# A transformer layer's FFN on one core: gate and up projections by one level of Strassen, the down projection as a stage of its own

**Profile.** One profiled execution on the slowest core, in us unless ns is written; L12 is line 12 of the kernel. 1 busy time (PEld: TensorE's weight loads), 2 busy tenths in 40 slices (PEclk: granted clock), 3 DMA queues, 4 the chain that ended last, 5 costly groups with the idle time before them and its releaser, 6 DMA issues. The chain is left out here.

```text
span 3556.0 us, 64277 instructions
## 1 busy us (share of the span) xinstructions
PE 3342.3 (94%) x25969; PEld 2901.4 (82%) x25969; DVE 2049.0 (58%) x3391; ACT 1436.0 (40%) x2774; POOL 424.3 (12%) x653
## 2 busy tenths in 40 slices
PE   7999999977899996999897999999999999999997
PEld 7999989954788885666686997888888889988995
DVE  2655566755345543666687556555555556656755
ACT  1334444444244443666443334323432333343333
POOL 0000000021455642000132000000000000000000
PEclk9999999987899998999998999999999999999999
DMA  7577666741111105333475745343433433644532
GB/s 227 160 229 234 195 196 189 202 143 57 29 36 46 38 27 171 115 127 126 147 218 185 212 138 157 104 138 100 139 98 101 148 119 113 183 145 123 159 104 94
DMA packets 652291, 486.56 MB, mean 137 GB/s; under 512 B 63288, under 2 KB 598055, under 8 KB 651947
## 3 DMA queue, kind: packets, MB, share of 16 engines
q1 hardware_dynamic: 607416, 396.74, 37.9%
q0 software_dynamic: 23376, 65.93, 5.3%
q10 hardware_dynamic: 21216, 19.93, 1.8%
HBM read 397.51 MB, written 86.05 MB: 136 GB/s over the span
## 5 line engine op out<-in xcount | busy, mean ns | idle before, releaser
L1220 PE MATMUL ps_gate_up<-h2T_group_high,w_gate_up_high 128*128 128x384 f32 (+1 forms) x1760 | 627.9, 357 | 2.3 <-DVE w_gate_up_low L1317 2.3
L1221 PE MATMUL ps_gate_up<-h2T_group_low,w_gate_up_high 128*128 128x384 f32 (+1 forms) x1760 | 627.6, 357 | 0.0
L1222 PE MATMUL ps_gate_up<-h2T_group_high,w_gate_up_low 128*128 128x384 f32 (+1 forms) x1760 | 627.5, 357 | 0.0
L1220 PEld LDWEIGHTS ps_gate_up<-h2T_group_high,w_gate_up_high 128*128 128x128 f32 x1760 | 331.2, 188 | 29.9 <-issue 2.4
L1221 PEld LDWEIGHTS ps_gate_up<-h2T_group_low,w_gate_up_high 128*128 128x128 f32 x1760 | 331.2, 188 | 27.5
L1222 PEld LDWEIGHTS ps_gate_up<-h2T_group_high,w_gate_up_low 128*128 128x128 f32 x1760 | 331.2, 188 | 27.4
L1255 ACT ACTIVATE w_gate_up_high<-w_gate_up 128x1024 fp32r<-128x1024 f32 x220 | 233.1, 1059 | 176.4 <-PE ps_gate_up L1222 150.7
L1317 DVE TENSOR_TENSOR w_gate_up_low<-w_gate_up,w_gate_up_high 128x1024 fp32r<-128x1024 f32 x220 | 268.9, 1222 | 51.0 <-ACT w_gate_up_high L1255 50.8
L1323 DVE TENSOR_TENSOR w_down_low<-w_down_ring,w_down_high 128x512 fp32r<-128x512 f32 x220 | 152.2, 692 | 234.3 <-ACT w_down_high L1261 234.1
L433 PE MATMUL ps_feature<-hT_high,w_in_high 128*128 128x384 f32 (+1 forms) x816 | 272.0, 333 | 9.9 <-DVE hT_low L607 8.4
L435 PE MATMUL ps_feature<-hT_high,w_in_low 128*128 128x384 f32 (+1 forms) x816 | 266.9, 327 | 0.0
(11 more groups left out here) (444 smaller groups left out, 6782.0 us busy)
## 6 DMA issues: line engine op xcount, KB each, us to landing
w_gate_up<-in_w_gate SPq DMA_DIRECT2D x110, 512.0 KB, 3.7
w_gate_up<-in_w_up SPq DMA_DIRECT2D x110, 512.0 KB, 3.8
w_down_ring<-in_w_down SPq DMA_DIRECT2D x220, 256.0 KB, 2.7
w_in_ring<-in_w_in SPq DMA_DIRECT2D x84, 512.0 KB, 4.3
w_ada_ring<-in_w_ada SPq DMA_DIRECT2D x48, 512.0 KB, 5.2
early_w_chunk<-in_cache_c_k SPq DMA_DIRECT2D x32, 512.0 KB, 6.8
early_w_chunk<-in_cache_c_v SPq DMA_DIRECT2D x32, 512.0 KB, 5.0
d_convT<-scratch_convT SPq DMA_DIRECT2D x17, 576.0 KB, 4.3
```

Of the source, the lines that this page charges most:

```text
L1220: pe.matmul(out, w_high, h_high, start=(k == 0), stop=False)
L1221: pe.matmul(out, w_high, h_low, start=False, stop=False)
L1222: last = pe.matmul(out, w_low, h_high, start=False, stop=(k == DC - 1))
```

**Starting point.**

| | before |
|---|---|
| device time, median of 3 (lowest to highest) | 3552.53 us (3551.84 to 3553.97) |
| profiled execution: its own time / span of its profile | 3557.62 / 3556.0 us |
| mean granted TensorE clock over the span | 0.971 |
| PE, PE weight load, DVE, ACT, POOL busy | 94%, 82%, 58%, 40%, 12% |
| DMA, mean over the span / highest of the 40 slices | 137 / 234 GB/s |
| gate and up matmuls (L1220 to L1222): number, busy | 5280, 1883.0 us |

**Task.**

```python
x = layer_norm(ALPHA * x + g_m * mix, ln1_g, ln1_b)
h = x * (1 + sc_f) + sh_f                                     # (tokens, 1024)
gconv, new_fbuf = causal_dwconv(h @ w_gate, ffn_c, ffn_conv_w) # 3 taps along the tokens, per channel
f = (silu(gconv) * (h @ w_up)) @ w_down                       # w_gate, w_up: 1024 x 2816; w_down: 2816 x 1024
x = layer_norm(ALPHA * x + g_f * f, ln2_g, ln2_b)             # an output
```

**Modification.** The gate and up projections are computed by one level of Strassen's scheme. The quarters are pairs of channel chunks (c and c + 11), halves of the 1024 features and halves of a piece of tokens. A unit is one channel pair of one of the two projections over one piece; it takes 7 products of 4 x 3 matmuls with 368 or 360 columns, in place of 8 products. There are 3 pieces of 736, 720 and 720 tokens, 11 pairs and 2 projections: 66 units. GpSimd makes the sums of weight quarters and of input quarters, and also the product of up and SiLU; ScalarE and VectorE split seven operands for every unit, and VectorE adds the seven products out of PSUM into the four quarters of the result. Two of the products are accumulated by TensorE on top of an earlier one in the same bank.

The gated rows go to DRAM (`hidden`), and a new stage behind a barrier does the down projection: groups of 4, 4, 4, 3 and 2 tiles, and in every step both the weight and the hidden chunk are loaded into rings of 6, split and multiplied as before. `stage_mix_out` no longer makes or stores `h2T_low`; the three masks that only `build_constants` wrote are dropped.

```diff
 def stage_mix_out(...):
-            def low_of_h(n, slot, uses):              # GpSimd, for every tile
-                pool.tensor_tensor(flat(hT_low), flat(hT), flat(hT_high).bitcast(F32), ALU.subtract
-                                   ).then_inc(s["low_ready"], 1)
-                act.activation(flat(hT_high, slot), flat(hT, slot), ACT.Identity).then_inc(s["high_ready"], 1)
-                sp.dma_start(S["h2T_low"][...], hT_low[:, slot]).then_inc(low_stored[slot], 16)
-def stage_ffn(nc, K, IN, OUT, S):
+def stage_ffn_up(nc, K, IN, S, last_raw):
+    PIECES = ((0, 368), (736, 360), (1456, 360))
+    PAIRS = FC // 2
+    PER = 2 * PAIRS
+    UNITS = len(PIECES) * PER
+    PRODUCTS, HALF_K = 7, DC // 2
+    M5, M2, M3, M4, M1, M6, M7 = range(PRODUCTS)
+    LOW_OF = {M5: 1, M2: 1, M3: 2, M4: 2, M1: 3, M6: 4, M7: 4}
+    BANK_OF = {M5: 0, M2: 1, M3: 2, M4: 3, M1: 4, M6: 2, M7: 3}
+            def load_x(p):                                             # SyncE
+                if p:
+                    sp.wait_ge(s["x_low_ready"], PRODUCTS * p)
+                for k in (1, 0):
+                    sp.dma_start(x_raw[:, ks, 0:2 * n], S["h2T"][...]).then_inc(s["x_loaded"], 16)
+            load_w(0)
+            load_x(0)
+            load_w(1)
+            sum_ends(0)                                                # GpSimd, before its loop
+            x_difference(0, M3)
+            x_difference(0, M4)
+            sum_diagonal(0)
+            x_add(0, M6)
+            x_add(0, M7)
+            x_diagonal(0)
+            sum_differences(0)
+            for u in range(UNITS):
+                if is_up(u) and last_piece(g):
+                    sample_rows(g, u)
+                if ahead:
+                    sum_ends(u + 1)
+                if not is_up(u):
+                    if g:
+                        gate_hidden(g - 1)
+                    history(g)
+                if ahead:
+                    sum_diagonal(u + 1)
+                    sum_differences(u + 1)
...
+            for u in range(UNITS):                                     # TensorE
+                for i in range(PRODUCTS):
+                    pe.wait_ge(s["low_ready"], 4 * u + LOW_OF[i])
+                    if u % PER == 0:
+                        pe.wait_ge(s["x_low_ready"], PRODUCTS * p + i + 1)
...
+                    if i == M6:
+                        pe.wait_ge(s["added"], 6 * u + 1)
+                    if i == M7:
+                        pe.wait_ge(s["added"], 6 * u + 2)
+                    out = ps[:, BANK_OF[i], 0:n]
+                    for k in range(HALF_K):
+                        pe.matmul(out, w_high[:, i, cols], x_high[:, i, k, 0:n], start=(k == 0 and i not in (M6, M7)), ...)
+                        pe.matmul(out, w_high[:, i, cols], x_low[:, i, k, 0:n], ...)
+                        last = pe.matmul(out, w_low[:, i, cols], x_high[:, i, k, 0:n], ...)
+            for u in range(UNITS):                                     # VectorE
+                if u:
+                    first_early(u - 1)
+                low(u, 4)
+                if is_up(u):
+                    convolve(g)
+                first_late(u)
+                if ends:
+                    x_rest(p + 1, M5)
+                if ahead:
+                    low(u + 1, 1)
+                second_early(u)
+                if ends:
+                    x_rest(p + 1, M2)
+                    x_rest(p + 1, M3)
+                diagonal_part(u)
+                if ends:
+                    x_rest(p + 1, M4)
+                if ahead:
+                    low(u + 1, 2)
+                second_late(u)
+                if ends:
+                    x_rest(p + 1, M1)
+                if ahead:
+                    low(u + 1, 3)
+                if ends:
+                    x_rest(p + 1, M6)
+                    x_rest(p + 1, M7)
+def stage_ffn_down(nc, K, IN, OUT, S, last_raw):
+    TILES_OF = (4, 4, 4, 3, 2)
+    RING, SPLIT = 6, 2
+            for n in range(FGROUPS * STEPS):                           # SyncE
+                if n >= RING:
+                    sp.wait_ge(s["wd_split"], n - RING + 1)
+                    sp.wait_ge(s["hidden_split"], n - RING + 1)
+                sp.dma_start(wd[:, r], IN["w_down"][0, ...]).then_inc(loaded[r], 16)
+                sp.dma_start(hid[:, r, 0:TILES_OF[it] * P], S["hidden"][c, :, ...]).then_inc(loaded[r], 16)
+            def round_step(n):                                         # ScalarE
+                act.wait_ge(loaded[r], 32 * (n // RING + 1))
+                if n >= SPLIT:
+                    act.wait_ge(s["step_done"], n - SPLIT + 1)
+                act.activation(wd_high[:, n % SPLIT], wd[:, r], ACT.Identity).then_inc(s["wd_high_ready"], 1)
+                act.activation(act_high[:, n % SPLIT, 0:tokens], hid[:, r, 0:tokens], ACT.Identity
+                               ).then_inc(s["hidden_high_ready"], 1)
```

More of the change, by code:

```diff
@@ L1062, in stage_ffn @@
[L1062 to L1083, removed]
+        ps_D = ctx.enter_context(nc.psum_tensor("ps_down", [P, 2, FT, 512], F32))
+        s = signals(nc, ctx, "down", "lnrow_loaded y_stored hidden_high_ready hidden_split wd_high_ready wd_split "
+                             "step_done down_done down_copied stats_done rstd_done y_ready last_ps last_copied rows_stored")
@@ L1085, in stage_ffn @@
+        loaded = [signal(nc, ctx, "down", f"loaded{b}") for b in range(RING)]
+        x_loaded = [signal(nc, ctx, "down", f"x_loaded{b}") for b in range(2)]
         block = ctx.enter_context(nc.Block())
@@ L1088, in _ @@
         def _(sp):
[L1089 to L1115, removed]
@@ L1155, in rstds @@
                         minus_half[:, 0:tiles]).then_inc(s["rstd_done"], 1)
-            def store_y(it):
+            pool.memset(minus_half[:], -0.5)
+            pool.memset(eps[:], LN_EPS)
+            pool.drain()
+            load_x(0)
+            load_x(1)
+            pool.dma_start(ln_g, row_broadcast(IN["ln2_g"])).then_inc(s["lnrow_loaded"], 16)
+            pool.dma_start(ln_b, row_broadcast(IN["ln2_b"])).then_inc(s["lnrow_loaded"], 16)
+            pool.wait_ge(s["last_copied"], 2)
@@ L1180, in _ @@
+                if it + 2 < FGROUPS:
+                    load_x(it + 2)
             rstds(FGROUPS - 1)
-            first = BEFORE[FGROUPS - 1]
-            for t in range(LT):
+            final, tiles = FGROUPS - 1, TILES_OF[-1]
+            for t in range(tiles):
                 pool.wait_ge(s["y_ready"], FGROUPS + t)
-                dst = (OUT["y_prompt"][0, (first + t) * P:(first + t + 1) * P, :] if t < LT - 1
+                dst = (OUT["y_prompt"][0, (BEFORE[final] + t) * P:(BEFORE[final] + t + 1) * P, :] if t < tiles - 1
@@ L1194, in _ @@
-            pe.wait_ge(s["rows_loaded"], 32)
-            for c in range(FC):
-                pe.transpose(ps_gu[:, 0, 0, c * FFN_CONV:(c + 1) * FFN_CONV], rows[0:FFN_CONV, c * P:(c + 1) * P],
-                             K["ident"][0:FFN_CONV, 0:FFN_CONV])
-                last = pe.transpose(ps_gu[:, 0, 1, c * HR:(c + 1) * HR], rows[32:32 + HR, c * P:(c + 1) * P],
-                                    K["ident"][32:32 + HR, 32:32 + HR])
-            last.then_inc(s["taps_ps"], 1)
-            pe.wait_ge(s["taps_ready"], 1)
@@ new lines, in _ @@
+            turn_last(range(0, 16))
+            for n in range(FGROUPS * STEPS):
+                if n == 4:
+                    pe.wait_ge(s["last_copied"], 1)
+                    turn_last(range(16, FC))
+                it, j = n // STEPS, n % STEPS
+                half, c, tiles = j // FC, j % FC, TILES_OF[it]
+                pe.wait_ge(s["wd_split"], n + 1)
+                pe.wait_ge(s["hidden_split"], n + 1)
+                if c == 0 and it:
+                    pe.wait_ge(s["down_copied"], 2 * BEFORE[it - 1] + (half + 1) * TILES_OF[it - 1])
+                if c == 0 and half == 1 and it == 0:
+                    pe.wait_ge(s["last_copied"], 2)
+                for t in range(tiles):
+                    tok = slice(t * P, (t + 1) * P)
+                    for part, (h, w) in enumerate(((act_high, wd_high), (act_high, wd_low), (act_low, wd_high))):
+                        last = pe.matmul(ps_D[:, half, t], h[:, n % SPLIT, tok], w[:, n % SPLIT],
+                                         start=(c == 0 and part == 0), stop=(c == FC - 1 and part == 2))
+                    if c == FC - 1 and t < tiles - 1:
+                        last.then_inc(s["down_done"], 1)
+                last.then_inc(s["step_done"], 1)
@@ L1301, in _ @@
+            for n in range(FGROUPS * STEPS):
+                round_step(n)
+                if n in (1, 6):
+                    part = int(n == 6)
+                    c0, c1 = (0, 16 * P) if part == 0 else (16 * P, D_FF)
+                    act.wait_ge(s["last_ps"], part + 1)
+                    act.activation(out_rows[:, c0:c1], ps_D[0:NL, 1].rearrange("p a b -> p (a b)")[:, 0:c1 - c0], ACT.Identity
```

(69 more changed lines are left out.)

724 lines of the change are left out of this document (415 added, 309 removed).

**Forecast.** TensorE's matmul stream was taken to bound the FFN: 115 us saved, less 22 (first unit), 12 (piece changes) and 15 (drain), plus 10 (leaner ends), net 76 us faster, so 3477 us, range 3450 to 3520.

**Effect.** New time over old: 1.0269, so slower.

| | before | after |
|---|---|---|
| device time, median | 3552.94 us | 3647.53 us (3646.05 to 3652.7) |
| ratio to before, 95% interval | | 1.0269 (1.0251 to 1.0287) |
| span of the profiled execution | 3556.0 us | 3651.1 us |
| mean granted TensorE clock | 0.971 | 0.957 |
| DVE, ACT, POOL busy | 58%, 40%, 12% | 66%, 41%, 30% |

The change made the kernel 95 us slower, where 76 us of gain had been forecast. The windows of the kernel after show where the time lies; columns as in the earlier trace rows: the up stage from its first to its last matmul, the down stage, its last group (2 tiles) alone, and the tail.

The account below looks back on a forecast made before the run.

Parts of the forecast that it names:

- the helpers should fit: Per pair of units, 27.5 us of TensorE: VectorE has about 19 us of work, GpSimd some 17 us.
- The rival that was priced: VectorE's convolution or GpSimd's sums hold TensorE 3 us in each of 33 pairs: 99 us, 3576 us; slower 0.07.
- The pace of a matmul of 360 columns: Gate and up projections: 163.1 ns a matmul, 166.5 with 368 columns; 1026 us become 911, saving 115 us.
- the drain between the stages: Between up and down stages: a store, a barrier and first loads cost 15 us.
- leaner ends: Stage ends after the mixing stage and behind the last two tiles return 10 us.
- The first unit: Start of the up stage: 4 MB must land, some 18 us, then five GpSimd sums; 22 us lost.
- A piece change: At each of two piece changes, about 12 us of extra splits in VectorE's queue: 6 us lost each, 12 together.
- The new grouping of the down stage: The down projection keeps its matmuls; its new grouping of tiles was counted as even.

**Why the prediction was wrong: VectorE's instructions with two SBUF inputs wait for GpSimd.**

The forecast was 3477 us, 76 us faster; the kernel took 3647.5 us, 95 us slower. The up stage took 1096 us from its first to its last matmul where the forecast's terms give 945 (151 us too little), and the down stage 553 us where it was counted as unchanged (536 before: three groups of three tiles at 97 us, two of four at 122 and 124; 17 too little). Start and tail together returned 1 us where 10 was put down: the stage ends are 12 us leaner, but the way from the first load to the first product is 11 us longer.

**The main cause: "the helpers should fit".** The forecast added up VectorE's work for a pair of units (19 us of 27.5) and GpSimd's (17 us) from durations of the kernel before, where GpSimd does hardly anything in this stage. Side by side they cost more, and this is the main cause of the 95 us lost. With GpSimd summing weights, VectorE's subtraction of 1024 elements went from 1222 ns to 1733 and 2550, and a convolution step of 720 elements took 1840 ns where some 970 is its time undisturbed. VectorE was busy 933 us in the stage, 28.3 us for each of the 33 pairs. Some 300 of the 933 us are time beyond the undisturbed durations (an estimate from the mean and the undisturbed time of each shape); the rest is the 19 us a pair that was forecast. So the work was counted rightly, and what failed is that the two engines' times were taken as independent. Instructions that read one input from PSUM kept their time. With GpSimd's weight sums left out (the splits then read plain quarters), the up stage fell from 1096 to 968 us and the kernel to 3521 us; with the convolution's sum moved to PSUM, the step fell from 1840 to 972 ns with GpSimd still at work. In the kernel before, idle additions on GpSimd raised the same instructions to 1510 (from 1222) and 1452 ns (from 619), idle fills, which read nothing, left both unchanged.

The Trainium skill says this, on the page "SBUF — State Buffer", section "Who interferes with whom": a VectorE instruction with two SBUF inputs contends with a GpSimd instruction that reads SBUF, not with one that only writes it, and one with at most one SBUF input does not contend outside the 2-port modes. The trace agrees on all three: 1222 to 1510 ns beside additions, 1222 beside fills, 529 ns for the PSUM additions beside the weight sums. VectorE's copies and multiplications by a scalar, with one SBUF input, did slow down beside the fills (a copy of two elements from 164 to 884 ns); whether they ran in a 2-port mode no run here shows.

The forecast could have been checked with one more sum. The two engines' demands must be added where they exclude one another: VectorE's two-SBUF work in a pair is 7 subtractions of 1222 ns and 4 steps of some 985, 12.5 us; GpSimd's is 12 us of weight sums, 3.4 of gate products and about 1 of copies, 16.4 us (estimates from 2380 ns for 1024 elements on GpSimd). Together that is 28.9 us in 27.5 us of TensorE: if the two exclude one another wholly, no order of the work fits. With the convolution put behind the two additions that TensorE waits for, and nothing else changed on VectorE, a pair took 29.3 us on average outside the first units of the pieces.

**The rival that was priced.** The strongest way to the other side was named rightly: VectorE works in order, and the convolution stands ahead of the addition that the sixth product waits for. It was priced at 3 us a pair, 99 us. Gaps at the sixth and seventh product cost 103 us; what was not priced is that after many of them the matmuls restart at the lower clock level (0.30 us from start to start in place of 0.165), another 43 us, part of it after the starts of pieces. Its chance of 0.07 was the fault: it rested on VectorE having 8 us to spare. Order mattered beside the contention. Putting the additions that the sixth and seventh products wait for ahead of the convolution took 73 us from the up stage, the convolution's sum in PSUM 86, both together 122. With both, a pair asks by the same estimate for 25 us of the time that the two engines exclude one another in, the urgent additions no longer stand behind the convolution, and 63 of the 66 units ran at the matmuls' own pace.

**Terms that were right.** The pace of a matmul of 360 columns (163 to 165 ns), so that a unit without waits takes 13.9 to 14.1 us against 13.7 to 14.0; the drain between the stages (13.5 us from last to first matmul, 15 forecast). The tail is 5 us shorter, and the stage's first weight load is issued 7 us earlier (1946.6 in place of 1953.7 us), about the 10 us put down for leaner ends.

**Terms that were mis-sized.** The first unit lost some 35 us, not 22: from the first load to the first product 22 us pass in place of 11, and then the unit takes 38 us in place of 14. The load was priced about right; the input's sums and splits behind it ran side by side and took longer (GpSimd's sums 4.0 to 4.6 us where 3.4 was estimated, VectorE's splits up to 4.8 where 1.65 is undisturbed). A piece change cost 14 us, not 6: seven splits of the new input stand in VectorE's queue together with the convolution; with GpSimd's weight sums left out it cost 10. The new grouping of the down stage was counted as even; its last group, two tiles, took 86 us for 60 us of matmuls. With three buffers for the split operands in place of two the down stage fell from 553 to 532 us and that group to 70: a step of two tiles lasts 1.36 us on TensorE, less than a round of ScalarE's rounding and VectorE's subtraction (1.69 us from the start of the one to the end of the other). What keeps the group 10 us above its matmuls stays open.

**Where the forecast gain was.** With the running sum in PSUM, the urgent additions first, three split buffers, the tiles in groups of 4, 4, 3, 3, 3 and the work at piece changes put in another order, the kernel took 3492.5 us (0.9824 of before, 0.9808 to 0.9841), 15 us above the forecast and inside its range. So the arithmetic of the matmuls held; the changed kernel did not get it because its two helpers stood in each other's way, and because VectorE's order put TensorE's next need behind the slowed work.

**What to carry to other kernels.**

Before giving elementwise work to GpSimd beside a busy VectorE, add both engines' times for instructions that read two tensors from SBUF (VectorE) and that read SBUF at all (GpSimd): if the sum exceeds the bound engine's time, the work does not fit, however idle each engine looks alone. The rule is an estimate: here 28.9 us of such work did not fit in 27.5, and 25 did. It leaves out VectorE's copies and multiplications by a scalar, which were slowed even beside GpSimd's writes. Where the work does not fit, put one of VectorE's operands in PSUM; here that gave a convolution step half its time back. When fewer matmuls are bought with more helper work, look in VectorE's queue for what TensorE needs next and put it first.

**What the runs showed of the hardware that was not expected.**

- GpSimd's busy time does not tell what it costs VectorE. In the kernel before, beside idle additions (two SBUF inputs, 1278 ns at the shortest) a convolution step of 384 elements went from 619 to 1452 ns, beside idle copies (one input, 613 ns) only to 813, though GpSimd was busy longer (134 of 175 us against 128); beside fills it stayed at 619. Whether the number of inputs or the length of each instruction makes the difference was not separated.
- Fills, which read nothing, are not free for all of VectorE's instructions: one of its copies of two elements went from 164 to 884 ns beside them, its multiplications by a scalar from 422 to 772.
- A convolution step was delayed by most of a GpSimd instruction or not at all: in the changed kernel 58 of 88 convolution steps of 720 or 736 elements took 967 to 987 ns and 30 took 3142 to 4009; a single subtraction of 1024 elements took up to 3433 ns, 1222 ns and most of a weight sum of GpSimd (2.4 us) more.
- TensorE restarted at half its clock after some waits of about 4 us in the middle of a busy stage, and not after others as long (matmuls 0.30 us apart in place of 0.165, granted clock 0.54 over the 3.4 us behind one such wait); in the up stage of the changed kernel the granted clock was 0.95, with the convolution's sum in PSUM and the urgent additions first 0.97.
